# A decoder layer on 8 cores: weights as contiguous tiles, another load order at the start, five modulation buffers

**Profiler page.** The page is one execution under the profiler, slowest core; times in us unless marked ns, Lnnn a source line. Parts: engine busy times, 40 slices in busy tenths (PEclk is TensorE's granted clock), DMA queues, the critical chain, the costliest instruction groups (busy, mean ns, idle before and its releaser), DMA issues.

```text
span 2245.6 us, 24311 instructions; the slowest of 8 cores (2213.1 to 2245.6 us)
## 1 busy us (share of the span) xinstructions
PE 1430.6 (64%) x8150; PEld 669.5 (30%) x8289; DVE 744.5 (33%) x1270; ACT 661.5 (29%) x1066; POOL 324.9 (14%) x358
## 2 busy tenths in 40 slices
PE   0178889469995022554463454555439999479993
PEld 0034444134442001231131122123114444134441
DVE  0122210332103152662566377176342210432203
ACT  0221111411122003444454354344451111511121
POOL 0222221021100311121120112111001111001110
PEclk9989999689998555776775777677669999689997
DMA  7969996467852956862552356353234557446763
GB/s 178 109 62 122 130 89 66 54 63 84 92 52 27 156 51 111 78 61 24 56 50 26 34 52 61 33 56 38 26 45 57 76 64 68 85 77 75 83 65 88
DMA packets 454663, 158.46 MB, mean 71 GB/s; under 512 B 338704, under 2 KB 446224, under 8 KB 454544
## 3 DMA queue, kind: packets, MB, share of 16 engines
q0 software_dynamic: 423712, 130.31, 56.2%
q1 hardware_dynamic: 30832, 26.61, 4.3%
HBM read 274.13 MB, written 13.05 MB: 128 GB/s over the span
## 4 chain that ended last, share of the span: by engine, by line
PE 53%; DMA 13%; DVE 13%; issue 9%; ACT 9%; SPq 1%; POOL 1%; DVEq 0%; ACTq 0%; POOLq 0%
PE pb L181 52%; DMA wada<-w_ada 7%; DVE tmp L209 3%; DVE xT_sb L197 3%; DMA w_ring<-w_in 3%; DMA wo<-w_out 2%; DVE mtmp L209 2%; SPq L175 1%; DMA wd<-w_down 1%; ACT hy L192 1%; DVE TL L209 1%; ACT T L192 1%; ACT L192 1%; PE pb L185 1%; DVE Zs L213 1%
## 5 line engine op out<-in xcount | busy, mean ns | idle before, releaser
L181 PE MATMUL pb<-hy,wg 128*128 128x512 bf16 x1361 | 336.2, 388 | 14.3 <-ACT hy L192 11.4
L181 PE MATMUL pb<-hy,wu 128*128 128x512 bf16 x1382 | 333.9, 382 | 1.6 <-issue 0.2
L181 PE MATMUL pb<-actT,wd 128*128 128x512 bf16 x1378 | 312.8, 382 | 13.0 <-DMA wd<-w_down 11.5
L197 DVE TENSOR_TENSOR actT<-sg,pb 128x512 bf16<-128x512 f32 x176 | 121.0, 688 | 502.9 <-PE pb L181 486.0
L192 ACT ACTIVATE sg<-pb 128x512 f32<-128x512 f32 x176 | 105.1, 597 | 469.4 <-PE pb L181 452.2
L181 PE MATMUL pb<-mhT,w_ring 128*128 128x512 bf16 x752 | 186.8, 410 | 59.5 <-ACT mhT L192 56.8
L181 PEld LDWEIGHTS pb<-hy,wu 128*128 128x128 bf16 x1408 | 139.1, 99 | 170.8 <-issue 8.3
L181 PEld LDWEIGHTS pb<-actT,wd 128*128 128x128 bf16 x1408 | 137.4, 98 | 175.7 <-issue 15.5
L181 PEld LDWEIGHTS pb<-hy,wg 128*128 128x128 bf16 x1408 | 133.8, 99 | 165.9 <-issue 23.3
L175 POOL DMA_DIRECT2D w_ring<-w_in x120 | 105.6, 882 | 445.0 <-PE pb L181 383.8
L209 DVE SCALAR_TENSOR_TENSOR tmp<-hy,Gcoef,rstd 128x512 f32<-128x512 f32 x64 | 47.7, 746 | 356.3 <-ACT rstd L192 356.3
(11 more groups left out here) (198 smaller groups left out, 1502.6 us busy)
## 6 DMA issues: line engine op xcount, KB each, us to landing
w_ring<-w_in POOLq DMA_DIRECT2D x120, 256.0 KB, 6.3
wg<-w_gate POOLq DMA_DIRECT2D x44, 512.0 KB, 7.5
wu<-w_up POOLq DMA_DIRECT2D x44, 512.0 KB, 8.8
wd<-w_down POOLq DMA_DIRECT2D x32, 704.0 KB, 8.4
wada<-w_ada POOLq DMA_DIRECT2D x72, 256.0 KB, 7.7
wo<-w_out POOLq DMA_DIRECT2D x40, 256.0 KB, 4.6
xT_sb<-xT SPq DMA_DIRECT2D x4, 2048.0 KB, 30.2
yT<-xT_sb SPq DMA_DIRECT2D x4, 2048.0 KB, 6.9
```

Of the source, the lines that this page charges most:

```text
L181: self.op(self.pe, lambda e: e.matmul(_ap(out), _ap(lhsT), _ap(rhs), start=start, stop=stop), R=[lhsT, rhs], W=[out], inc=inc)
L197: self.op(eng, lambda e: e.tensor_tensor(_ap(out), _ap(in0), _ap(in1), op), R=[in0, in1], W=[out])
```

**Starting point.**

| | before |
|---|---|
| time, median of three | 2237.68 us |
| the profiled execution: span of its slowest core | 2245.6 us |
| TensorE matmul busy | 1430.6 us (64%) |
| VectorE, ScalarE, GpSimd busy | 744.5, 661.5, 324.9 us |
| DMA queue of GpSimd (weights) | 423712 packets, 130.31 MB |
| all DMA packets, of them under 512 B | 454663, 338704 |
| chain that ended last, by engine | PE 53%, DMA 13%, VectorE 13%, issue 9%, ScalarE 9% |
| time from issue to landing: `w_ada`, `w_in`, `w_out` tile (256 KB) | 7.7, 6.3, 4.6 us (medians) |
| the same: gate, up (512 KB), down tile (704 KB) | 7.5, 8.8, 8.4 us (medians) |
| the same: a block of x (2048 KB), `c` (68 KB) | 30.2, 16.7 us |

**Task.**

```python
def layer(x, c, h0, conv0, S0, starts_sequence, lb, p):
    mod = (jax.nn.silu(c) @ w_ada + b_ada).reshape(c.shape[0], N_MOD, 1, D_MODEL)
    sh1, sc1, g1, shm, scm, gm, sh2, sc2, g2 = [mod[:, i] for i in range(N_MOD)]
    h = modulate(rms_norm(x, ln_ffn1_pre), sh1, sc1)
    x = x + 0.5 * g1 * rms_norm(swiglu(h, ffn1_w_gate, ffn1_w_up, ffn1_w_down), ln_ffn1_post)
    h = modulate(rms_norm(x, ln_mix_pre), shm, scm)
    proj = h @ w_in                      # 1024 -> 3072
    ...                                  # causal conv, RG-LRU and HGRN2 recurrences
    mix = jnp.concatenate([o_lru, o_hg.astype(x.dtype)], axis=-1) @ w_out
    x = x + gm * rms_norm(mix, ln_mix_post)
    h = modulate(rms_norm(x, ln_ffn2_pre), sh2, sc2)
    x = x + 0.5 * g2 * rms_norm(swiglu(h, ffn2_w_gate, ffn2_w_up, ffn2_w_down), ln_ffn2_post)
    return x, h_new.astype(x.dtype), conv_new.astype(x.dtype), S_new.astype(x.dtype)
```

**Change tried.** All weight matrices except the two small block-diagonal ones are handed over by the host cut into tiles, `[tile, 128 partitions, pieces, columns]`, so that each partition's row of a tile is one contiguous piece of DRAM (4 KB in f32 for `w_ada`, `w_in` and `w_out`, 8 KB for gate and up, 11 KB for down). At the start `c` is loaded first, then the constants, the first block of x, the samples; the other three blocks of x are issued when the scale of the first stage (`Acoef[0]`) has been computed. The ring of `w_ada` gets five buffers. Two masks that nothing used go out of the constants `kc` (608 KB become 96 KB).

```diff
-    wada_d = DI("w_ada", [D, 9 * D])
-    wg_d = [DI("w_gate1", [D, DFF]), DI("w_gate2", [D, DFF])]
...
-    wd_d = [DI("w_down1", [DFF, D]), DI("w_down2", [DFF, D])]
-    win_d = DI("w_in", [D, 3 * D])
-    wout_d = DI("w_out", [D, D])
+    wada_d = DI("w_ada", [72, 128, 8, 128])
+    wg_d = [DI("w_gate1", [NJ // 2, 128, 8, 256]), DI("w_gate2", [NJ // 2, 128, 8, 256])]
...
+    wd_d = [DI("w_down1", [8, 128, NJ, 128]), DI("w_down2", [8, 128, NJ, 128])]
+    win_d = DI("w_in", [24, 128, 8, 128])
+    wout_d = DI("w_out", [8, 128, 8, 128])
...
+    kb.dma(sp, "in", cT[:], cT_d.rearrange("(c p) t -> p c t", p=128), W=[cT])
     kb.dma(sp, "in", cst[:], cst_d, W=[cst])
+    kb.dma(sp, "in", xT[:, :, 0:512], xT_dv[:, :, 0:512], W=[Sl(xT, 0)])
+    kb.dma(sp, "in", xsT[:], xsT_d.rearrange("(c p) t -> p c t", p=128), W=[xsT])
     kb.dma(sp, "in", kc[:], kc_d, W=[kc])
-    kb.dma(sp, "in", xsT[:], xsT_d.rearrange("(c p) t -> p c t", p=128), W=[xsT])
-    for blk in range(4):
-        kb.dma(sp, "in", xT[:, :, blk * 512:(blk + 1) * 512], xT_dv[:, :, blk * 512:(blk + 1) * 512],
-               W=[Sl(xT, blk)])
+    def load_rest_of_x():
+        for blk in range(1, 4):
+            kb.dma(sp, "in", xT[:, :, blk * 512:(blk + 1) * 512], xT_dv[:, :, blk * 512:(blk + 1) * 512],
+                   R=[Acoef[0]], W=[Sl(xT, blk)])
...
-            kb.dma(pool, "w", ring[n % len(ring)][:], wada_v[:, :, g * 128:(g + 1) * 128], W=[ring[n % len(ring)]])
+            kb.dma(pool, "w", ring[n % len(ring)][:], wada_d[n], W=[ring[n % len(ring)]])
...
-                mod_state["ring"] = [SB(f"wada{i}", [128, 8, 128], BF16, fs) for i in range(3)]
+                mod_state["ring"] = [SB(f"wada{i}", [128, 8, 128], BF16, fs) for i in range(5)]
                 for _ in range(16):
                     mod_piece([pb[5], pb[6], pb[7]])
+                load_rest_of_x()
...
-                    kb.dma(pool, "w", wd[dc_ % 2][:], wd_v[:, :, dc_ * 128:(dc_ + 1) * 128], W=[wd[dc_ % 2]])
+                    kb.dma(pool, "w", wd[dc_ % 2][:], wd_d[fi][dc_], W=[wd[dc_ % 2]])
...
+    def tiles(w, width):
+        k, n = w.shape
+        return np.ascontiguousarray(w.reshape(k // 128, 128, n // width, width).transpose(2, 1, 0, 3))
```

More of the change, by code:

```diff
@@ L32 @@
 K_MASK = 128
-K_M0 = 192
-K_M1 = 704
-NKC = 1216
+NKC = 192
 class Sl:
@@ L252, in _build @@
     kc_d = DI("kc", [128, NKC])
-    wada_d = DI("w_ada", [D, 9 * D])
-    wg_d = [DI("w_gate1", [D, DFF]), DI("w_gate2", [D, DFF])]
-    wu_d = [DI("w_up1", [D, DFF]), DI("w_up2", [D, DFF])]
-    wd_d = [DI("w_down1", [DFF, D]), DI("w_down2", [DFF, D])]
-    win_d = DI("w_in", [D, 3 * D])
-    wout_d = DI("w_out", [D, D])
+    wada_d = DI("w_ada", [72, 128, 8, 128])
+    wg_d = [DI("w_gate1", [NJ // 2, 128, 8, 256]), DI("w_gate2", [NJ // 2, 128, 8, 256])]
+    wu_d = [DI("w_up1", [NJ // 2, 128, 8, 256]), DI("w_up2", [NJ // 2, 128, 8, 256])]
+    wd_d = [DI("w_down1", [8, 128, NJ, 128]), DI("w_down2", [8, 128, NJ, 128])]
+    win_d = DI("w_in", [24, 128, 8, 128])
+    wout_d = DI("w_out", [8, 128, 8, 128])
     wabd_d = DI("w_a_bd", [128, 4, 128])
@@ L295, in _build @@
     yT_dv = yT_d.rearrange("(c p) t -> p c t", p=128)
+    cT = SB("cT_sb", [128, 8, 17], F32)
+    siluT = SB("siluT", [128, 8, 17], BF16)
+    kb.dma(sp, "in", cT[:], cT_d.rearrange("(c p) t -> p c t", p=128), W=[cT])
     kb.dma(sp, "in", cst[:], cst_d, W=[cst])
+    kb.dma(sp, "in", xT[:, :, 0:512], xT_dv[:, :, 0:512], W=[Sl(xT, 0)])
+    kb.dma(sp, "in", xsT[:], xsT_d.rearrange("(c p) t -> p c t", p=128), W=[xsT])
     kb.dma(sp, "in", kc[:], kc_d, W=[kc])
-    kb.dma(sp, "in", xsT[:], xsT_d.rearrange("(c p) t -> p c t", p=128), W=[xsT])
-    for blk in range(4):
-        kb.dma(sp, "in", xT[:, :, blk * 512:(blk + 1) * 512], xT_dv[:, :, blk * 512:(blk + 1) * 512],
-               W=[Sl(xT, blk)])
+    def load_rest_of_x():
+        for blk in range(1, 4):
+            kb.dma(sp, "in", xT[:, :, blk * 512:(blk + 1) * 512], xT_dv[:, :, blk * 512:(blk + 1) * 512],
+                   R=[Acoef[0]], W=[Sl(xT, blk)])
     kb.op(dve, lambda e: e.memset(ones_d[:], 1.0 / 1024.0), W=[ones_d])
@@ L307, in _build @@
     kb.op(dve, lambda e: e.memset(one_col[:], 1.0), W=[one_col])
-    cT = SB("cT_sb", [128, 8, 17], F32)
-    siluT = SB("siluT", [128, 8, 17], BF16)
-    kb.dma(sp, "in", cT[:], cT_d.rearrange("(c p) t -> p c t", p=128), W=[cT])
     kb.A(siluT[:], cT[:], AF.Silu)
-    wada_v = wada_d.rearrange("(c p) n -> p c n", p=128)
     mod_state = {"ring": None, "order": list(range(72)), "issued": 0, "done": 0, "nbank": 0}
@@ L319, in mod_prefetch @@
             n = mod_state["issued"]
-            g = mod_state["order"][n]
-            kb.dma(pool, "w", ring[n % len(ring)][:], wada_v[:, :, g * 128:(g + 1) * 128], W=[ring[n % len(ring)]])
+            kb.dma(pool, "w", ring[n % len(ring)][:], wada_d[n], W=[ring[n % len(ring)]])
             mod_state["issued"] += 1
@@ L338, in mod_piece @@
         mod_prefetch(n + len(ring))
-        g = mod_state["order"][n]
+        g = n
         wb = ring[n % len(ring)]
@@ L384, in ffn @@
                   Sl(hy[:, 4096:8192].rearrange("p (c t) -> p c t", t=512), 2)]
-            wg_v = wg_d[fi].rearrange("(c p) n -> p c n", p=128)
-            wu_v = wu_d[fi].rearrange("(c p) n -> p c n", p=128)
-            wd_v = wd_d[fi].rearrange("(j p) n -> p j n", p=128)
             cnt = {"n": 0, "m": 0, "q": 0, "t": 0, "r": 0}
@@ L422, in load_gu @@
                 def load_gu(jg_):
-                    kb.dma(pool, "w", wg[jg_ % 2][:], wg_v[:, :, jg_ * 256:(jg_ + 1) * 256], W=[wg[jg_ % 2]])
-                    kb.dma(pool, "w", wu[jg_ % 2][:], wu_v[:, :, jg_ * 256:(jg_ + 1) * 256], W=[wu[jg_ % 2]])
+                    kb.dma(pool, "w", wg[jg_ % 2][:], wg_d[fi][jg_], W=[wg[jg_ % 2]])
+                    kb.dma(pool, "w", wu[jg_ % 2][:], wu_d[fi][jg_], W=[wu[jg_ % 2]])
                 load_gu(0)
@@ L528, in mixer @@
             rstd = SB("mrstd", [128, 512], F32, mx)
-            win_v = win_d.rearrange("(c p) n -> p c n", p=128)
-            wout_v = wout_d.rearrange("(c p) n -> p c n", p=128)
             pr_order = [c2 for c in range(4) for c2 in (c, 4 + c)] + [8 + 4 * i + h for h in range(4) for i in range(4)]
@@ L544, in w_prefetch @@
                     fc = w_seq[i]
-                    kb.dma(pool, "w", w_ring[i % NWB][:], win_v[:, :, fc * 128:(fc + 1) * 128], W=[w_ring[i % NWB]])
+                    kb.dma(pool, "w", w_ring[i % NWB][:], win_d[fc], W=[w_ring[i % NWB]])
                     wst["issued"] += 1
@@ L598, in wout_phase @@
                     wb = wo[dcx % 2]
-                    kb.dma(pool, "w", wb[:], wout_v[:, :, dcx * 128:(dcx + 1) * 128], W=[wb])
+                    kb.dma(pool, "w", wb[:], wout_d[dcx], W=[wb])
                     py = pb[dcx % 2]
@@ L761, in mixer @@
                 kb.op(dve, lambda e_: e_.memset(hst[:], 0.0), W=[hst])
-                m0 = kc[:, K_M0:K_M0 + 512]
-                m1 = kc[:, K_M1:K_M1 + 512]
                 maskb = kc[0:64, None, K_MASK:K_MASK + 64].broadcast_to([64, 8, 64])
@@ L988, in _consts @@
     kcv[:64, K_MASK:K_MASK + 64] = (s <= t).astype(np.float32)
-    m0 = (np.arange(512) % 64 != 0).astype(np.float32)
-    kcv[:, K_M0:K_M0 + 512] = m0[None, :]
-    kcv[:, K_M1:K_M1 + 512] = 1.0 - m0[None, :]
     return kcv
@@ L1024, in bd @@
         return o
+    def tiles(w, width):
+        k, n = w.shape
+        return np.ascontiguousarray(w.reshape(k // 128, 128, n // width, width).transpose(2, 1, 0, 3))
     shared = {
         "cst": cst, "kc": kcv,
[L1028 to L1033, removed]
+        "w_ada": tiles(f("w_ada")[0], 128),
+        "w_gate1": tiles(f("ffn1_w_gate")[0], 256), "w_up1": tiles(f("ffn1_w_up")[0], 256),
+        "w_down1": tiles(f("ffn1_w_down")[0], 128),
+        "w_gate2": tiles(f("ffn2_w_gate")[0], 256), "w_up2": tiles(f("ffn2_w_up")[0], 256),
+        "w_down2": tiles(f("ffn2_w_down")[0], 128),
+        "w_in": tiles(f("w_in")[0], 128), "w_out": tiles(f("w_out")[0], 128),
         "w_a_bd": bd(f("lru_w_a")[0]), "w_x_bd": bd(f("lru_w_x")[0]),
```

**Forecast.** TensorE was taken to bound most of the span but wait for loads, 186 of 2237.7 us; gains of 50, 17, 25 and 15 make 107, with the clock 112, giving 2126 us, range 2090 to 2165.

**Outcome.** Change in run time: -3.8%.

The changed kernel takes 0.9619 of the time of the kernel before, 95% interval 0.9585 to 0.9652: 2150.49 and 2151.28 us against 2231.44 to 2239.89 us, about 85 us less. The forecast was 2126 us, 2090 to 2165.

The account below looks back on a forecast made before the run.

Parts of the forecast that it names:

- That c waited behind x for 53.1 us: Start: TensorE idles 53.1 us until silu(c) is there, c being queued behind all of x; after the change c lands within some 10 us.
- I take 50 us of gain, less if block 1 of x, issued late, holds the second prenorm: Start: 88 us of waits for silu and w_ada before, 37 us of loading after; 50 us of gain.
- 6.3 MB at 170 GB/s: Start: 16 tiles of w_ada (4.2 MB) and the first block of x (2.1 MB) have to come, taking 37 us.
- to about 5: 17: First stage's matmuls: 22.2 us of w_ada waits fall to about 5, a gain of 17 us.
- w_in: 25 of 47.8: Waits for w_in tiles: 25 of 47.8 us gained, as loads of the sample states still compete after the barrier.
- w_out and w_down: 15 of 28: Waits for tiles of w_out (16.5 us) and w_down (11.5 us): 15 of 28 us gained.
- A few more: Whole kernel: a few more us from a clock that falls less often in waits, raising the sum from 107 to 112 us.
- A packet costs about 50 ns in either, so its size sets the rate: Both DMA queues: about 50 ns a packet at 308 or 863 bytes; contiguous tiles make weight packets grow severalfold.
- 170 GB/s between the two queues: Weight queue: estimated rate after the change, between 103 GB/s of the weight queue and 276 GB/s of the other.
- The way to a slower kernel that was named, conversion as the only limit: Weight queue: if conversion limits it, no weight wait shrinks and late x contends, about 2255 us; slower by over 0.5%: chance 0.02.

**Why the prediction was right in kind and promised some 25 us too much.**

The main cause of the outcome is that TensorE waits less for loads, in two places. The new order of the loads makes the start shorter: with the new order and the five buffers but the old weight layout, the first gate matmul comes at 76.4 us, with the whole change at 76.7, before at 108.4. Contiguous tiles make the rest shorter: with the layout alone, the time from the first down matmul of the first stage to the last one of the last stage is 1849.0 us, with the whole change 1849.3, before 1883.0. The 16.6 us between the two, in the gate and up matmuls of the first stage, belong to both: the layout alone brings that stretch from 201.5 to 185.5 us, five buffers alone to 186.3. The measured sum is 31.7 + 16.6 + 33.7 = 82.0 us on the median core, and the time of the slowest core fell by about 85, where 112 were forecast. Two terms of the forecast were 18 and 16 us too large and a third 5; that the total missed by only some 25 us was luck in part, since matmuls that ran shorter gave back more than was put down for them.

- **That c waited behind x for 53.1 us: right.** silu(c) starts at 5.7 us after the change and at 51.9 before, medians of the cores (a landing "within some 10 us" was forecast), and the wait is gone.
- **"I take 50 us of gain, less if block 1 of x, issued late, holds the second prenorm": too large, the measured gain is 31.7.** The forecast of 6.3 MB at 170 GB/s, 37 us behind a c that lands within 10, puts the scale of the first stage (`Acoef`, on which its first matmuls wait) at 47 us. It came at 46.2, where it had come at 88.1 (medians of the cores; the line below is that of the profiled core before). Two steps failed. By the prediction's own numbers, 88 us before and 47 after, the gain up to the scale is 41 us and not 50; it measured 41.8. And the condition was named but not priced: the second block of x was issued only when the scale was there, the chain stood on it for 25.2 us, and from the scale to the first gate matmul it took 30 us instead of 20. With every small load and the second block of x ahead it took 20 us again, but the scale came at 50.4, with w_ada waits of 44.8 us instead of 29.8 as the block now shared the DMA engines with w_ada: 5.9 us of the 10 were won back.

```profile
L209 DVE SCALAR_TENSOR_TENSOR Acoef<-modT,cst_sb x1: 301/301/301, 94.1 to 94.1; 128x136 f32<-128x136 f32 x1
```

- **The 22.2 us of w_ada waits in the matmuls, "to about 5: 17": right in size, 16.6 us, and the waits fell to none.** The prediction put it down to faster tiles. With the layout alone and three buffers 4.4 us of these waits were left, so the tiles do what was forecast of them; but the runs show that more buffers suffice as well: five buffers with the slow tiles left none. With three buffers the changed kernel took 2154.8 and 2156.9 us, with five 2150.5 and 2151.3.
- **"w_in: 25 of 47.8": mis-sized, the waits went to 39.0, by 8.8.** All of these waits lie in the sample stage, behind the first barrier; in the four blocks of the prompt TensorE waited for no tile of w_in, before or after. What it waited for before the matmuls of w_in from 640 to 820 us, before, then after:

```profile
  DMA w_ring<-w_in: 47.8, 23
```

```profile
  DMA w_ring<-w_in: 39.0, 23
```

  The stretch of these 24 tiles shortened from 58.1 to 46.5 us (medians of the cores, from first to last matmul). TensorE is busy for 8.68 us of it in both, so it still goes at the pace of its tiles. 4 MB of sample states are loaded at the same time, as the prediction said; whether they hold the tiles back was not tried.
- **"w_out and w_down: 15 of 28": 10.0,** from 16.5 to 10.1 and from 11.5 to 7.9 us.
- **"A few more" from a clock that falls less often in waits, 5 us of the 112: too small, if it was the clock.** On the six cores with all matmuls in both traces the same 8289 matmuls were busy for 12.0 to 17.6 us less. That a higher clock did it is not shown: the mean granted clock of the two dies was 0.818 and 0.820 before, 0.819 and 0.820 after.
- **"A packet costs about 50 ns in either, so its size sets the rate", with 170 GB/s between the two queues: the rate was near, the rule wrong.** The weight queue made 160 GB/s. But its packets grew from 308 to 2556 bytes and then cost 0.378 x 16 x 2148.5 us / 50976 = 255 ns and not 50. The way to a slower kernel that was named, conversion as the only limit, did not come about: with the layout alone the queue's share fell from 56.2% to 36.2%. What limits it now was not tried. The Trainium skill, "DMA: Bandwidth & Descriptors", section "Why small descriptors are slow (HBM only)", tells of a fixed overhead per packet, 3 of 11 cycles at 256 bytes; by that figure the rate would rise by at most 11/8, an estimate of 1.4 times. The trace agrees in direction and shows more, 160/103 = 1.56 times, so this overhead alone does not explain it.

**What to carry to other kernels.**

Put every small load that starts a chain ahead of all large ones on its queue, and check each of them: moving `kc` and one block of x forward while the samples stayed behind made the changed kernel 15 us slower (2166 us against 2151). Where one part of the work only waits for the rate of a stream of tiles, a few more buffers or a faster stream can each remove the same wait, so their gains are not to be added: the layout alone gained 57.3 us up to the last down matmul, the new order and the five buffers with the old layout 49.8, and all together 82.0. A load that is deferred until something else is ready has to be priced by its own time to landing, 25 us here, less what its consumer would have waited anyway: 10 us were lost here.

**What was not expected of the hardware.**

- With an eighth of the weight packets the cores end closer together. In the profiled executions the spans of the eight cores lay between 2213.1 and 2245.6 us before, 32 us apart, and between 2141.0 and 2148.5 after. With the layout alone they were 11 us apart (2165.8 to 2176.5), with row-major weights and the new order 22 (2167.0 to 2189.2), with five buffers alone 28 (2182.3 to 2210.2). The metric is the slowest core, so the narrower spread counts too; why the cores spread was not tried.
- A 64 KB load issued behind two 2 MB loads on the same queue held SyncE for 18.4 us at its issue and landed only at 72.5 us. Loads of SyncE also slowed those of GpSimd: with the small loads and the second block of x early, the w_ada waits rose from 29.8 to 44.8 us. The Trainium skill, "DMA: Bandwidth & Descriptors", section "Issuing engines are not separate DMA queues", says that DMAs of all engines run on the same 16 DMA engines and interleave; this trace agrees.
- A GpSimd issue of a w_in tile fell from 882 to 533 ns when each partition's row became one piece instead of eight, and that of a down tile (22 pieces) from 1347 to about 530 ns. Whether it bounded anything was not tried; in the sample stage GpSimd was busy for 23.85 of 68 us before and for 14.79 of 58 after.
